# Forget-gate logits from side-by-side weight parts, bias and log-sigmoid by tokens

### Which function is being tuned?

```python
h = rms_norm(x, norm1_g, NORM_EPS)               # 256 tokens x 1024
p = h @ w_in
fq, fk, fv, f_logit, ... = jnp.split(p, idx, axis=-1)   # f_logit: 256 x 8 heads
log_f = jax.nn.log_sigmoid(f_logit + b_forget)
y_fox = forgetting_attention(q, k, v, log_f)     # adds cumsum(log_f)[t] - cumsum(log_f)[s] to the logits
...                                              # short conv, cross-attention, gates, w_out
y = moe(h2, w_router, b_router, w_up, b_up, w_down, b_down)   # top 4 of 32 experts
```

### Which lines change?

The high and low parts of the forget weights lie side by side in one tile of 16 columns, so that each of the two parts of the activations is multiplied once per block of rows (16 products; the product of low by low comes with them). The 16 x 256 sums are copied as they are. `forgetT` turns them to tokens and adds the two halves with four products against two column ranges of the identity. Bias, exp, log and the rest of the log-sigmoid then run on 128 partitions x 16 values, in the `forgetT` job instead of the `logit_f` job, and write `f_cols` directly; `cum` waits for that.

```diff
-        f_tmp = sb("f_tmp", [FOX_H, 3, SEQ], F32, y)
+        f_part = sb("f_part", [2 * FOX_H, SEQ], F32, y)
+        f_tmp = sb("f_tmp", [P, 2, NT, FOX_H], F32, y)
...
-        wf_hi = sb("wf_hi", [P, KD, FOX_H], F32R, y)
-        wf_lo = sb("wf_lo", [P, KD, FOX_H], F32R, y)
+        wf_parts = sb("wf_parts", [P, KD, 2, FOX_H], F32R, y)
...
 # ScalarE, finish_job
-                elif kind == "logit_f":
+                elif kind == "forgetT":
 
                     act.wait_ge(forget_neg, 1)
                     nc.scalar.activation(f_tmp[:, 1], f_tmp[:, 1], ACT.Exp).then_inc(act_step, 1)
...
 # VectorE, finish_job
                 elif kind == "logit_f":
                     dve.wait_ge(aux_ready, j + 1)
+                    nc.vector.tensor_copy(f_part[:], bank[0:2 * FOX_H, 0:SEQ]).then_inc(free, 1)
+                elif kind == "forgetT":
+                    dve.wait_ge(const_built, built("f_cols"))
                     dve.wait_ge(params_loaded, 16 * 3)
-                    nc.vector.tensor_scalar(f_tmp[:, 0], bank[0:FOX_H, 0:SEQ], cols[0:FOX_H, C_BF:C_BF + 1], None,
-                                            ALU.add).then_inc(free, 1)
+                    dve.wait_ge(aux_ready, j + 1)
+                    sums = bank[:, 0:NT * FOX_H].rearrange("p (t h) -> p t h", t=NT)
+                    bias = cols[:, C_BF:C_BF + FOX_H].unsqueeze(1).to_broadcast([P, NT, FOX_H])
+                    nc.vector.tensor_tensor(f_tmp[:, 0], sums, bias, ALU.add).then_inc(free, 1)
                     dve.wait_ge(free, j // 4 + 1)
                     nc.vector.scalar_tensor_tensor(f_tmp[:, 1], f_tmp[:, 0], -1.0, f_tmp[:, 0],
                                                    ALU.mult, ALU.min).then_inc(forget_neg, 1)
                     dve.wait_ge(forget_log, 1)
-                    nc.vector.scalar_tensor_tensor(f_tmp[:, 2], f_tmp[:, 0], 0.0, f_tmp[:, 1],
+                    nc.vector.scalar_tensor_tensor(f_cols[:, :, R_POS:R_END], f_tmp[:, 0], 0.0, f_tmp[:, 1],
                                                    ALU.min, ALU.subtract).then_inc(forget_ready, 1)
-                elif kind == "forgetT":
-                    dve.wait_ge(const_built, built("f_cols"))
-                    dve.wait_ge(aux_ready, j + 1)
-                    logs = bank[:, 0:NT * FOX_H].rearrange("p (t h) -> p t h", t=NT)
-                    nc.vector.tensor_copy(f_cols[:, :, R_POS:R_END], logs)
-                    nc.vector.tensor_scalar(f_cols[:, :, R_NEG:R_NEG + FOX_H], logs, -1.0, None,
-                                            ALU.mult).then_inc(free, 1)
+                    dve.wait_ge(forget_ready, 1)
+                    nc.vector.tensor_scalar(f_cols[:, :, R_NEG:R_NEG + FOX_H], f_cols[:, :, R_POS:R_END], -1.0, None,
+                                            ALU.mult).then_inc(forget_ready, 1)
...
 # TensorE, do_job
                     for k in range(KD):
-                        for c, (a, w) in enumerate(((hT_hi, wf_hi), (hT_lo, wf_hi), (hT_hi, wf_lo))):
-                            ins = nc.tensor.matmul(bank[0:FOX_H, 0:SEQ], w[:, k], a[:, k],
-                                                   start=(k == 0 and c == 0), stop=(k == KD - 1 and c == 2))
+                        for c, a in enumerate((hT_hi, hT_lo)):
+                            ins = nc.tensor.matmul(bank[0:2 * FOX_H, 0:SEQ],
+                                                   wf_parts[:, k].rearrange("p a h -> p (a h)"), a[:, k],
+                                                   start=(k == 0 and c == 0), stop=(k == KD - 1 and c == 1))
                 elif kind == "forgetT":
 
                     bank = bank_of(j)
-                    pe.wait_ge(forget_ready, 1)
+                    job_read("logit_f", 0)
                     for t in range(NT):
-                        ins = nc.tensor.transpose(bank[:, t * FOX_H:(t + 1) * FOX_H], f_tmp[:, 2, t * P:(t + 1) * P],
-                                                  ident[0:FOX_H, 0:FOX_H])
+                        for c in range(2):
+                            ins = nc.tensor.matmul(bank[:, t * FOX_H:(t + 1) * FOX_H], f_part[:, t * P:(t + 1) * P],
+                                                   ident[0:2 * FOX_H, c * FOX_H:(c + 1) * FOX_H],
+                                                   start=(t == 0 and c == 0), stop=(t == NT - 1 and c == 1),
+                                                   skip_group_check=True)
                 elif kind == "cum":
 
                     bank = bank_of(j)
-                    job_read("forgetT", 0)
+                    pe.wait_ge(forget_ready, 2)
```

More of the change, by code:

```diff
@@ L47 @@
 C_XQ, C_XK, C_FQ, C_FK, C_BF = 36, 37, 38, 39, 40
-NCOLS = 41
+NCOLS = C_BF + FOX_H
 R_NEG, R_POS, R_END = 64, 96, 104
@@ L337, in hybrid_block @@
         squares = sem("squares")
+        forget_parts = sem("forget_parts")
         forget_neg = sem("forget_neg")
@@ L849, in _ @@
                             finish_job(j, kind, arg)
-                    nc.scalar.activation(wf_hi[:], wf[:], ACT.Copy).then_inc(wf_hi_done, 1)
+                    nc.scalar.activation(wf_parts[:, :, 0], wf[:], ACT.Copy).then_inc(wf_hi_done, 1)
                     for t in range(NT):
@@ L1166, in _ @@
             dve.wait_ge(wf_hi_done, 1)
-            nc.vector.tensor_tensor(wf_lo[:], wf[:], plain_f32(wf_hi[:]), ALU.subtract).then_inc(wf_lo_done, 1)
+            nc.vector.tensor_tensor(wf_parts[:, :, 1], wf[:], plain_f32(wf_parts[:, :, 0]), ALU.subtract).then_inc(wf_lo_done, 1)
             for step in range(0, NP):
@@ L1971 @@
     cols[:, C_XQ], cols[:, C_XK] = a["xa_q_g"][0], a["xa_k_g"][0]
-    cols[:FOX_H, C_BF] = a["b_forget"][0]
+    cols[:, C_BF:C_BF + FOX_H] = a["b_forget"][0][None, :]
     cols[:FOX_D, C_FQ], cols[:FOX_D, C_FK] = a["fox_q_g"][0], a["fox_k_g"][0]
```

### Where does the old version spend its time?

How to read it: one execution, slowest core, us unless ns; L and a number is a source line. 1 busy time by engine, 2 the same in 40 slices (tenths; PEclk the granted TensorE clock), 3 DMA queues, 4 the chain that set the end, 5 groups by cost and what they waited for, 6 DMA issues and landing times.

```text
span 1172.8 us, 13610 instructions
## 1 busy us (share of the span) xinstructions
PE 1122.6 (96%) x5603; PEld 528.7 (45%) x5603; DVE 390.0 (33%) x719; ACT 275.6 (24%) x430; POOL 69.4 (6%) x88
## 2 busy tenths in 40 slices
PE   8999999999999999999999999999999999999987
PEld 7789988885333333333333333333333333333322
DVE  5767776663222222222222322222222212122212
ACT  6765364342111121111111111111111111011001
POOL 6424400000000000000000000000000000000000
PEclk9999999999999999999999999999999999999999
DMA  7564449988999999999999999999999999999996
GB/s 286 208 229 151 159 147 386 421 324 319 425 434 431 428 434 433 431 431 431 433 430 434 431 431 430 432 433 430 431 430 435 431 433 431 430 427 427 427 427 267
DMA packets 27971, 451.20 MB, mean 385 GB/s; under 512 B 3680, under 2 KB 3808, under 8 KB 7328
## 3 DMA queue, kind: packets, MB, share of 16 engines
q1 hardware_dynamic: 25920, 447.23, 90.6%
q10 hardware_dynamic: 2016, 3.48, 0.9%
HBM read 449.65 MB, written 1.05 MB: 384 GB/s over the span
## 4 chain that ended last, share of the span: by engine, by line
PE 71%; DMA 18%; DVE 4%; ACT 2%; issue 1%; another core or an unknown queue 1%; SPq 1%; POOL 0%; DVEq 0%; ACTq 0%; POOLq 0%
PE aux L1782 30%; DMA ring<-w_up_dram 17%; PE aux L1863 14%; PE acc L1584 11%; PE aux L1679 4%; PE acc L1577 3%; PE acc L1765 2%; DMA raw<-w_front_dram 1%; DVE w_lo L965 1%; PE aux L1689 1%; PE aux L1812 1%; SPq L494 1%; PE aux L1839 1%; DVE pick_w L1247 1%
## 5 line engine op out<-in xcount | busy, mean ns | idle before, releaser
L1782 PE MATMUL aux<-ring,xgT 128*64 128x512 f32 x2048 | 460.4, 599 | 27.2 <-DMA ring<-w_up_dram 25.4
L1782 PEld LDWEIGHTS aux<-ring,xgT 128*64 128x64 f32 x2048 | 147.3, 138 | 313.5 <-issue 261.8
L1863 PE MATMUL aux<-ring,aT 128*64 128x512 f32 x992 | 225.0, 595 | 0.5 <-DMA ring<-w_down_dram 0.5
L1327 DVE TENSOR_SCALAR glu<-aux 128x512 f32<-128x512 f32 x32 | 22.1, 692 | 372.5 <-PE aux L1782 372.5
L1863 PEld LDWEIGHTS aux<-ring,aT 128*64 128x64 f32 x992 | 68.0, 136 | 114.7 <-issue 113.0
L965 DVE TENSOR_TENSOR w_lo<-raw,w_hi 128x1024 fp32r<-128x1024 f32 x80 | 100.5, 1280 | 44.0 <-ACT w_hi L726 43.2
L906 ACT ACTIVATE sig<-glu 128x512 f32<-128x512 f32 x32 | 20.2, 630 | 393.1 <-DVE glu L1327 393.1
L726 ACT ACTIVATE w_hi<-raw 128x1024 fp32r<-128x1024 f32 x80 | 83.3, 1057 | 76.0 <-PE acc L1584 44.8
L915 ACT ACTIVATE y_hi<-aux,slot_w 128x512 fp32r<-128x512 f32 x31 | 21.3, 687 | 246.7 <-PE aux L1863 246.7
L1584 PE MATMUL acc<-w_hi,hT_hi 128*128 128x512 f32 x188 | 74.7, 397 | 1.6 <-DVE hT_lo L977 1.6
L1584 PE MATMUL acc<-w_lo,hT_hi 128*128 128x512 f32 x188 | 73.2, 389 | 0.0
(11 more groups left out here) (325 smaller groups left out, 1030.9 us busy)
## 6 DMA issues: line engine op xcount, KB each, us to landing
ring<-w_up_dram SPq DMA_DIRECT2D x48, 4096.0 KB, 47.7
ring<-w_down_dram SPq DMA_DIRECT2D x24, 4096.0 KB, 45.6
ring<-w_up_dram SPq DMA_DIRECT2D x29, 2048.0 KB, 45.5
raw<-w_front_dram SPq DMA_DIRECT2D x39, 1024.0 KB, 5.1
ring<-w_down_dram SPq DMA_DIRECT2D x11, 2048.0 KB, 15.0
ring<-w_up_dram SPq DMA_DIRECT2D x6, 1024.0 KB, 6.1
ring<-w_down_dram SPq DMA_DIRECT2D x12, 512.0 KB, 26.3
ring<-w_down_dram SPq DMA_DIRECT2D x4, 1024.0 KB, 7.5
```

The source lines that it names most:

```text
L1327: nc.vector.tensor_scalar(glu[:], bank_glu[:], LIMIT, None, ALU.min).then_inc(glu_ready, 1)
L1782: ins = nc.tensor.matmul(bank[64 * half:64 * half + 64, :], xgT[:, k], w_rows[:, c0 + half * W:c0 + (half + 1) * W], start=(k == 0), stop= ...
L1863: ins = nc.tensor.matmul(bank[64 * half:64 * half + 64, :], turned[:, j, 64 * ff_half:64 * ff_half + 64], w_rows[:, half * W:(half + 1) * ...
```

### How fast was the old version?

| | |
|---|---|
| time, median of 3 | 1175.18 us (1173.24 to 1175.7) |
| the profiled execution | 1174.54 us, span 1172.8 us |
| TensorE busy | 1122.6 us, 96% |
| VectorE, ScalarE, GpSimd busy | 390.0, 275.6, 69.4 us |
| TensorE busy from 14 to 31 us, and from 41 to 62 us | 17.00 of 17.00 us, 20.64 of 21.00 us |
| TensorE busy from 300 to 1172 us, DMA share there | 830.38 of 872 us, 0.99 |
| first piece-3 product; squares of k on ScalarE; first piece-6 product | 33.75; 43.28; 55.84 us |

### Did it help?

New time over old: 1.0017, so close to no change.

The changed kernel takes 1177.32 us (median; 1175.25 to 1178.59) for 1175.02 us before (1173.24 to 1176.43), 20 executions each: ratio 1.0017, 95% interval 1.0011 to 1.0023. So it is slower, by 2.3 us between the medians and by 1.3 to 2.7 us by the interval. That is inside the range given and, but for the upper end of the interval, inside the 0.2% that was called likeliest; it can be measured all the same, and it is about three times the 0.7 us that the sum came to. One execution of a later kernel (three DMA issues moved, exp in the log's place) took 2934.63 us, for 1174.32 to 1176.14 us of its eleven others, and is left out of its numbers. The profiled execution took 1176.57 us with a span of 1174.7 us; the one before 1174.54 and 1172.8.

A forecast was written before the change was run, and what follows sets the result against it. TensorE was taken to set the pace; earlier gains end at the last k transposes and the later k chain adds about 0.9 us, the sum coming to 0.7 us slower: 1175.9 us, range 1173.4 to 1178.2, within 0.2% likeliest (0.72).

The forecast's parts named there:

- The products: Forget-gate products on TensorE: 16 for 24 would end near 18.9 us; waiting for low weights leaves about 0.15 of 0.94 us.
- The turning: Logits to tokens on TensorE: eight short loads for two, 0.8 to 1.1 us, cancel against a 0.8 us wait that goes.
- The query transposes: TensorE's query transposes: their 0.7 us wait should go, as VectorE is some 3 us earlier there.
- The k chain: Squares of k to query-row copy: later exp and log move squares from 43.28 to about 44.3 us, adding about 0.9 us.
- The table load: ScalarE's 1.28 us load for the log: moves with exp and log to near 38 to 40 us, holding back later work.
- The other side: Strongest opposing case: the k chain does not move, the 0.9 us gained before it survives, 1173.5 us; faster given 0.12.
- the wider parameter columns: Follow-up rival at the front: columns 48 wide for 41, for the bias, arrive later and delay it; no chance given.

### Why was the prediction right in direction and short in size?

**Main cause.** The forget gate's exp and log moved to a place where ScalarE must first wait for VectorE's last memory split (it stood idle for 4.33 us), and where weight splits, query rows and the squares of k are queued behind them. With the same change, but exp, log and what follows them put behind the squares of k, the kernel took 1174.26 us for 1177.32: the whole loss of 2.3 us against 1175.02 us, and a little more, hangs on that place. What of the 2.3 us the longer chain takes, and what came on top, is told below; the second part is not settled.

**The products** (16 for 24, 0.94 us fewer, of which 0.15 would be left). Right. In the changed kernel TensorE waits 0.56 us for the low weights of the next piece, whose subtraction takes 2.72 us as before; from the first forget product to the next piece is 2.58 us (20.45 - 17.87) for 2.81 (19.84 - 17.03), 0.23 us saved. With the 16 products alone in the kernel before, and one VectorE operation more, the time was 1175.58 us: no gain in the whole.

**The turning** of the logits to tokens (two transposes become eight loads, 0.8 to 1.1 us, against a wait of 0.8 us that goes). Right: the loads take 0.96 us, the wait is gone, and from the last memory transposes to the next piece it is 1.94 us (34.31 - 32.37) for 2.10 (33.75 - 31.65).

**The query transposes** (0.7 us of waits go). Right, and more: from the first of them to the next piece it is 1.66 us (41.55 - 39.89) for 2.77 (42.10 - 39.33). Counted from the first product, TensorE reaches the k transposes 1.36 us earlier than before.

**The k chain** (the squares of k from 43.28 to about 44.3 us, 0.9 us added in the end). The mechanism was right and the squares were nearly so: they start at 45.25 us, or 44.43 without the 0.82 us by which that execution began later. The copy of the cumulative sums to the query rows followed, and TensorE lost all it had gained: it waits 2.72 us for 0.20, and comes out of the wait 1.16 us later than before, counted from the first product.

**The step that failed** is the last one: that behind the k chain about 0.9 us is added and everything after it only shifts. The chain alone adds 1.16 us in the traces, a little more than the term. The other 1.1 us of the 2.3 had no term in the sum, and where they come from is not settled. What the runs do show is that a wait of that length can have a price of its own. In the kernel with three DMA issues moved ahead of the log, which took the same 1177.34 us, the granted clock fell to half behind the 2.7 us wait, the next piece took 1.63 us more, and roughly 1.2 us of that reached the end of the span (an estimate: from the last k transposes to the end it was 1118.5 us, for 1117.3 in the changed kernel). The trace of the changed kernel does not show this, and neither does that of the kernel with exp in the log's place, which has the same wait; so it happens in some executions.

The times of the changed kernel fit this: 13 of its 20 executions took 1177.12 to 1178.59 us and seven took 1175.25 to 1176.57, with none between. The seven, the traced one among them, have a mean of 1176.1 us, 1.1 above the kernel before, about what the chain adds; the thirteen have one of 1177.8 us, and a mean granted clock over the whole execution of 0.989, for 0.991 of the seven. But none of the thirteen was traced, so that the lower clock behind the wait is what sets them apart is an inference and not shown. The spread alone says nothing, for the kernel before spreads nearly as far (1173.24 to 1176.43 us). That the time still fell inside the range is owed to the width of the range, and not to a term for this cost.

The Trainium skill, "TensorE: Matmul & The Clock Gate", Part 1, says that the array idles at 1.2 GHz and is released to 2.4 GHz by activity, and that the moment varies from run to run. The runs show the lower level and the full one behind the same wait, 0.51 of full speed in one execution and 1.00 in two others; what varies here is whether the clock falls at all.

**The table load** was named as part of what holds ScalarE. It is, but not by itself: with exp in the place of the log and no load there, TensorE's wait stayed at 2.7 us, because three DMA issues of ScalarE's queue (1.29 us) stand in the same place and had run beside the load (1.28 us). With the issues ahead of it, taking the load away cut the wait from 2.7 to 1.4 us. Of that 1.4 us, 0.8 also stood with the log-sigmoid put behind the squares of k. About 0.6 us (an estimate, 1.4 - 0.8) is left for ScalarE's standstill before the exp, 3.9 us in that run, and the two small operations behind it; no run takes these apart.

The Trainium skill, "ScalarE: Activation LUTs", section "What ACT_TABLE_LOAD costs", gives a load of about 1283 ns and a drain of about 1380 ns beside it for every change of set. The load agrees, 1.28 us. The drain does not show here: with the issues out of the way, leaving the load out brought the next split 1.28 us nearer to the exp (1.65 for 0.37 us), and the measurement decides.

**The other side** (the k chain does not move, 1173.5 us) did not happen in this kernel. With the log-sigmoid behind the squares of k it nearly did: 1174.26 us, 0.7 us below the kernel before (1174.98 us in the same comparison), but the ratio of 0.9996 (0.9987 to 1.0005) is no measurable gain.

**Not the cause:** the wider parameter columns. The kernel before with 48 columns took 1174.96 us.

### What carries over to other kernels?

When work moves to a later job, look at what stands behind that job on each engine that takes part: a few small operations that wait for another engine hold the whole queue behind them, DMA issues included. Put such a chain behind what others wait for and ahead of what needs its result; here that took the time from 1177.32 to 1174.26 us with the same instructions. And before one piece of a stretch is priced, see what runs beside it: here a table load of 1.28 us and three DMA issues of 1.29 us ran side by side, and only taking both out of the way shortened the wait.

### What did the runs show of the hardware?

A wait of 2.7 us in a stretch where TensorE is otherwise full was followed, in one of three traces, by a granted clock of 1.2 GHz for 3.35 us, 0.9 us after work came back (57.75 for 56.81); each split product then stood 0.43 us from the next, for 0.23. At the start the same happened in four of eight traces (a granted clock of 0.50 to 0.75 from 12 to 14 us, and 1.00 in the other four): with 48 columns in the kernel before, the first products, from 11.95 to 14.94 us, ran at 0.63 us each for 0.40, behind a wait of 1.59 us, while the kernel before showed the full clock behind one of 1.64 us and the changed kernel behind one of 2.49. So the length of the wait alone does not tell.

```profile
11.41 0.47 PE L1584 MATMUL acc<-w_hi,hT_hi 128*128 128x512 f32 x1 [1.59 <-DVE hT_lo L977]
11.72 0.43 PE L1584 MATMUL acc<-w_lo,hT_hi 128*128 128x512 f32 x1
11.95 0.63 PE L1584 MATMUL acc<-w_hi,hT_lo 128*128 128x512 f32 x1
12.38 0.63 PE L1584 MATMUL acc<-w_hi,hT_hi 128*128 128x512 f32 x1
```

That early loss did not reach the end: by the last k transposes that kernel stood at 55.61 us, for 55.46. Of the later one, 1.63 us, roughly 1.2 us did; TensorE is nearly full from there on (busy 236.17 of 238 us from 62 to 300 us in that trace).

Three DMA issues of ScalarE's queue took 1.29 us and ran beside a table load of 1.28 us on the same engine. Taking either away alone left the next weight split 1.64 to 1.65 us behind the exp; taking both away brought it to 0.37 us.
